# A hybrid attention and recurrence layer on eight cores: weight casts spread over the first stretch, transfers of SyncE issued nearer their use, and new durations for the planner

## The chip, the cores and the metric

The kernel runs on all 8 cores of one Trainium2 chip, one program on each core, without communication between cores. Time is device microseconds of the slowest core; lower is better. Each core has the engines PE (TensorE), DVE (VectorE), ACT (ScalarE), POOL (GpSimd) and SP (SyncE), and 16 DMA engines.

## The reference

One layer of a streaming encoder, on a prompt of 4 sequences of 8192 tokens and on 32 short samples with a cache of 2048 tokens.

```python
xn = rmsnorm(x, norm_mix_g)
proj = xn @ w_in                                # q latent | kv latent | k rope | rg_x | rg_gate
q = einsum(rmsnorm(c_q), w_uq); c_kv = rmsnorm(c_kv_raw)
s = (q_lat @ c_kv + q_rope @ k_rope) * SCALE    # mask: k_pos // 64 <= q_pos // 64
o_mla = softmax(s) @ c_kv  -> w_uv
xc = causal_dwconv(rg_x)                        # width 4
r, i = sigmoid(xc @ w_rg_a), sigmoid(xc @ w_rg_i)
h = linear_scan(a(r), sqrt(1 - a**2) * i * xc)
o_rg = h * gelu(rg_gate)
x = x + concat([o_mla, o_rg]) @ w_out
up = rmsnorm(x, norm_ffn_g) @ w_ffn_up          # 1024 -> 2 x 2816
upc = causal_dwconv(up)                         # width 3
x = x + (gelu(upc[..., :FF]) * upc[..., FF:]) @ w_ffn_down
y = rmsnorm(x, final_norm_g)                    # and the new caches and states
```

## The kernel before

Two cores share a prompt sequence. Each computes keys, values and the recurrence for all 8192 tokens (16 blocks of 512, 64 tiles of 128 tokens), and queries, attention, output projection and ConvFFN for its own 8 blocks (every second one). Each core also does four samples.

The work is written as threads, Python generators by engine and stage. X loads a token tile (`XT<-xp`, two buffers), squares it on ACT (L701), takes its inverse root on POOL (L710, L713), scales it on DVE (L720), transposes it on PE (L748) and writes `XNT` (L732). K makes the kv latents (L1060), transposes them (L1071), makes keys (L1087) and values (L1095), and stores them in DRAM as `kn_s` (from two buffers `KP`, copied by ACT L832 and DVE L968), `kr_s` and `vs_s` (from `VX`). Q makes queries. R is the recurrence, with weights `WR` that are loaded from DRAM for every block (L1330, L1333); behind each scan POOL copies the last state with L1427. S and V are attention (L1616, L1617, exponential L1627, L1684) on keys `KX` and values `VS` loaded from DRAM. F is the output projection (L1887), the up projection (L1908) and the down projection (L1927), each weight tile loaded into one of five buffers `WF` (L1757). T, G and H are the convolution and gate of the ConvFFN on ACT and DVE (L1962, L1981 to L2026).

The weights arrive in float32. POOL converts them once by DMA from DRAM to DRAM into bf16 copies: `wout_s` (8 transfers), `wup_s` (44) and `wdn_s` (24), in the text the 76 **casts**, all issued at L683 by the thread `W_gp`. The copies of the recurrence's weights, `wrgx_s` and `wrgg_s`, are made the same way, and so are the weights that stay on the chip (W_IN, W_UQX and others). In the kernel before, cast i may start when the squaring of a certain tile of X is done (tile 2 + i // 2 for the first 16, then one more tile per four casts), and when cast i - 16 has landed. The semaphores `L_cast` have 16 slots.

The order on each engine is made by `plan`: `forward` simulates all threads with the durations in `Stand` (microseconds, worked out from an instruction's form) and a model of two DMA lines, one for SP's transfers and one for POOL's; at each moment the ready step with the smallest priority is taken. `backward` works out the latest time of each step, which is the priority in the next round; the best of six rounds is written out. The chip then runs each engine's row in that fixed order, with semaphore waits only. POOL and SP issue their DMAs in order: an instruction or a DMA that waits for a semaphore holds everything behind it in its engine's row.

Of the kernel before, what the change touches and what calls it, by code (L numbers as in the profile page):

```python
# [26 lines left out]
NPAIR = 22  # L27
ND = 80
NACA = 6
VTAP = True  # L30
# [43 lines left out]

class Sig:
# [30 lines left out]
class Eng:  # L106
# [5 lines left out]

    def wait_ge(self, sem, value):
# [19 lines left out]
class Stand:  # L133


    def __init__(self, name):
        self.name = name
        self.e = self
        self.items = []
        self.request = None  # L140

    def take(self):
        out = (self.items, self.request)
        self.items, self.request = [], None
        return out
# [9 lines left out]
    def matmul(self, out, lhsT, rhs, start, stop, skip_group_check=False):  # L155
        return self.op(max(0.035, nfree(rhs) / 2400.0 + 0.003), 0.17)

    def transpose(self, out, in_, ident):
        return self.op(0.062, 0.19)

    def activation(self, out, in_, func, bias=None, scale=None, accum_out=None):
        ptr = sum(a is not None and not isinstance(a, (int, float)) for a in (bias, scale))
        d = 0.095 + nfree(in_) / 1200.0 + 0.093 * ptr + (0.19 if accum_out is not None else 0.0)
        return self.op(d, 0.09, table=SETS.get(func))

    def copy(self, out, in_):
        return self.op(0.1 + nfree(in_) / 1200.0, 0.09)

    def tensor_scalar(self, out, in0, scalar1, scalar2, op0, op1=None):
        if self.name == "pool":  # L170
            return self.op(0.25 + nfree(in0) * 0.0025)
        return self.op(0.14 + nfree(in0) * 0.00075)

    def scalar_tensor_tensor(self, out, in0, scalar, in1, op0, op1):
        return self.op(0.16 + nfree(in0) * 0.00108)

    def tensor_tensor(self, out, in0, in1, op):
        if self.name == "pool":
            return self.op(0.62 if op == ALU.pow else 0.25 + nfree(in0) * 0.0023)
        return self.op(0.15 + nfree(in0) * 0.00106)  # L180

    def tensor_copy(self, out, in_):
        if self.name == "pool":
            return self.op(0.3 + nfree(in_) * 0.0008)
        return self.op(0.15 + nfree(in_) * 0.0008)

    def reciprocal(self, out, in_):
        return self.op(0.1 + nfree(in_) * 0.0064)

    def tensor_tensor_scan(self, out, data0, data1, initial, op0, op1):  # L190
        return self.op(0.15 + nfree(data0) * 0.0022)

    def memset(self, ap, value):
        return self.op(0.15 + nfree(ap) * 0.001)
# [28 lines left out]
ROWS = ((4096, 320e3), (900, 280e3), (250, 210e3), (0, 60e3))  # L223
SHARE = dict(sp=0.33, pool=0.67)


ROUNDS = 6
# [10 lines left out]
def forward(threads, prio, commit):  # L238
# [21 lines left out]
    def ready(i):  # L260
        steps = threads[i][2]
        if at[i] == len(steps):
            return None
        _, items, request = steps[at[i]]
        if known[i] is None:
            t = 0.0
            own = set()
            for it in items:
                if not isinstance(it, tuple):
                    own.update(it.incs)  # L270
                elif it not in own:
                    v = done.get(it)
                    if v is None:
                        return None
                    t = max(t, v)
            known[i] = t
        t = known[i]
        if request is not None:
            best = None
            for o in request[1]:  # L280
                ts = [bank_time(b) for b in o]
                if None not in ts and (best is None or max(ts) < best):
                    best = max(ts)
            if best is None:
                return None
            t = max(t, best)
        return t

    while True:
# [11 lines left out]
        _, items, request = threads[i][2][at[i]]  # L301
# [37 lines left out]
    assert not left, [(e, n, [(s.name, k) for s, k in w], r) for e, n, w, r in left]  # L339
    return order, max(free.values()), given, before, log  # L340
# [46 lines left out]
def plan(programs, banks):  # L387
    threads = steps_of(programs)
    prio = [[x[0] for x in steps] for _, _, steps in threads]
    best = None  # L390
    for n in range(ROUNDS):
        got = forward(threads, prio, False)
        if best is None or got[1] < best[0]:
            best = (got[1], prio)
        late = backward(threads, got[4])
        prio = [[0.0] * len(steps) for _, _, steps in threads]
        for j, x in enumerate(got[4]):
            prio[x[0]][x[1]] = late[j]
    order, span, banks.given, banks.before, _ = forward(threads, best[1], True)
    return order, span  # L400


def build_program():
# [31 lines left out]
    w_up_d = din("w_up", [NPAIR, 2, 128, 8, 128])  # L435
# [121 lines left out]
    L_rgx, L_rgg, L_cast = sig("L_rgx", 4), sig("L_rgg", 4), sig("L_cast", 16)  # L557
# [43 lines left out]
    def C_gp(q):  # L601
# [33 lines left out]
        for c in range(4):  # L635
            q.wait_ge(*X_act.at("sq", c))
# [32 lines left out]
    def w_tile(kind, a, c, out, up, down):  # L669
        if kind == "u":  # L670
            return up[a, c].rearrange("p k n -> p (k n)")
# [5 lines left out]
    def W_gp(q):  # L677
        for i, x in enumerate(CASTS):
            t = 2 + i // 2 if i < 16 else 10 + (i - 16) // 4
            q.wait_ge(*X_act.at("sq", t))  # L680
            if i >= 16:
                q.wait_ge(*L_cast.at(*CASTS[i - 16]))
            q.e.dma_start(out=w_tile(*x, wout_s, wup_s, wdn_s), in_=w_tile(*x, w_out_d, w_up_d, w_dn_d)  # L683
                          ).then_inc(*L_cast.mark(*x))
            yield at_p(t // 4, (t % 4) * 0.1)
# [30 lines left out]
    def X_vec(q):  # L716
        for t in range(NTILE + 1):
# [94 lines left out]
    def K_scalar(q):  # L812
        for b in range(NBLK + 1):
# [404 lines left out]
    def Q_gp(q):  # L1218
        for k, s, t in q_tiles():
# [8 lines left out]
    def Q_vec(q):  # L1228
        for k, s, t in q_tiles():
# [110 lines left out]
    def R_scalar(q):  # L1340
        for b in range(NBLK + 1):
# [98 lines left out]
    def R_vec(q):  # L1440
        for b in range(NBLK + 1):
# [361 lines left out]
    def F_gp(q):  # L1803
        for k in range(NOWN):
# [14 lines left out]
    def F_vec(q):  # L1819
        q.wait_ge(*L_gfin.at())  # L1820
# [128 lines left out]
    def T_scalar(q):  # L1949
        for k in range(NOWN):  # L1950
# [20 lines left out]
    def T_vec(q):  # L1971
        for k in range(NOWN):
# [84 lines left out]
    def D_gp(q):  # L2057
        for c, nm, dim in ((0, "sq", D), (1, "qsq", NQ)):
# [8 lines left out]
    def D_vec(q):  # L2067
        q.wait_ge(*D_pool.at("r", 0))
# [211 lines left out]
    def E_vec(q):  # L2280
        q.wait_ge(*L_xd.at(1))
# [178 lines left out]
def _prep_inputs(inp):  # L2460
# [44 lines left out]
    shared["w_up"] = np.ascontiguousarray(w_up.reshape(8, 128, 2, NPAIR, 128).transpose(3, 2, 1, 0, 4))  # L2505
# [119 lines left out]
```

## Time and profile before

| | us |
|---|---|
| runs of the kernel before | 3134.8, 2833.46, 2845.75 (median 2845.75) |
| the profiled execution | 2823.59 |
| its span, slowest core (core 1) | 2822.5 |
| spans of the other cores | 2778.5 to 2819.5 |

The profiled execution is 22 us below the median. Its cores run at a mean granted TensorE clock of 0.954 to 0.961. Window times are counted from the start of core 1's span. One of the three runs, 3134.8 us, lies far above the others and is not used for differences.

### The profile page before, as it was taken

The numbers are of one execution on the slowest core, as the hardware profiler recorded it, in microseconds if no ns is written. First come the engines' busy times: TensorE is split into PE (matmuls) and PEld (weight loads), VectorE is DVE, ScalarE is ACT, GpSimd is POOL, SyncE is SP. The second block draws the span as 40 slices with busy tenths as digits, with TensorE's granted clock in tenths as the row PEclk, the third lists the DMA queues.
The fourth block names the chain that finished last, engine by engine and source line by source line (L and its number), as shares of the span: only waits on it lengthen the run. The fifth ranks groups of instructions, "written<-read, shape, count | busy, mean of one in ns | idle before, by whom it ended". The sixth has DMA issues, their size and how long they took to land.

```text
span 2822.5 us, 69997 instructions; the slowest of 8 cores (2778.5 to 2822.5 us)
## 1 busy us (share of the span) xinstructions
PE 2446.4 (87%) x22440; PEld 1526.2 (54%) x22440; DVE 1798.2 (64%) x3313; ACT 2040.4 (72%) x2876; POOL 460.4 (16%) x1187
## 2 busy tenths in 40 slices
PE   3465585899999899989999999999998899997876
PEld 2233342476557555755566555764565655575635
DVE  2465585867985697567855686459643356656584
ACT  1364384757986788779877999789997788886421
POOL 5224322203021101120102001020000111012000
PEclk7688798999999999999999999999999999999998
DMA  9848858757555655575557555575455766677633
GB/s 179 147 113 141 162 128 158 161 161 228 165 164 155 205 166 158 146 217 147 146 165 215 148 163 162 144 220 146 144 150 123 203 150 143 159 211 230 187 114 128
DMA packets 293113, 462.39 MB, mean 164 GB/s; under 512 B 47964, under 2 KB 131740, under 8 KB 292056
## 3 DMA queue, kind: packets, MB, share of 16 engines
q1 hardware_dynamic: 274760, 428.98, 54.1%
q0 software_dynamic: 18000, 28.94, 8.4%
q8 instruction: 193, 3.16, 0.5%
q14 instruction: 160, 1.31, 0.2%
HBM read 438.22 MB, written 70.00 MB: 180 GB/s over the span
## 4 chain that ended last, share of the span: by engine, by line
PE 64%; DMA 15%; issue 6%; ACT 6%; DVE 5%; SPq 3%; POOL 1%; DVEq 0%; ACTq 0%; POOLq 0%
PE PSA L1908 16%; PE PSA L1927 10%; PE PSA L1684 7%; PE PSA L1616 7%; PE PSA L1617 6%; PE PSA L1887 3%; PE PSA L1531 3%; DMA WF<-wout_s 2%; ACT PT L1627 2%; DMA kn_s<-KP 2%; PE PSA L1556 2%; DMA XT<-xp 2%; DMA CKVB<-cckv 1%; DMA wout_s<-w_out 1%; DMA y<-XMM 1%
## 5 line engine op out<-in xcount | busy, mean ns | idle before, releaser
L1627 ACT ACTIVATE PT<-PSA 128x1024 bf16<-128x1024 f32 (+2 forms) x1152 | 1105.6, 994 | 248.1 <-PE PSA L1617 238.2
L1908 PE MATMUL PSA<-XN2T,WF 128*128 128x512 bf16 x2816 | 679.5, 380 | 24.6 <-DVE ACB L1996 18.8
L1684 PEld LDWEIGHTS PSA<-VS,PT 128*128 128x128 bf16 x8832 | 419.6, 98 | 227.4 <-issue 33.9
L1616 PE MATMUL PSA<-QT,KX 128*128 128x512 bf16 (+1 forms) x1152 | 434.8, 378 | 80.3 <-ACT PT L1627 65.3
L1684 PE MATMUL PSA<-VS,PT 128*128 128x65 bf16 x8832 | 458.6, 195 | 14.3 <-DMA VS<-vs_s 9.6
L1617 PE MATMUL PSA<-QT,KX 128*128 128x512 bf16 (+2 forms) x1152 | 427.1, 371 | 0.0
L1908 PEld LDWEIGHTS PSA<-XN2T,WF 128*128 128x128 bf16 x2816 | 257.9, 98 | 307.0 <-issue 43.9
L1927 PE MATMUL PSA<-WF,HT 128*128 128x256 bf16 x2816 | 348.9, 275 | 11.7 <-DVE HT L2026 10.4
L1927 PEld LDWEIGHTS PSA<-WF,HT 128*128 128x128 bf16 x2816 | 271.2, 99 | 68.3 <-issue 13.0
L1616 PEld LDWEIGHTS PSA<-QT,KX 128*128 128x128 bf16 x1152 | 113.0, 98 | 163.9 <-issue 124.4
L1962 ACT ACTIVATE ACA<-PSA,CST 128x512 f32<-128x512 f32 x176 | 137.0, 781 | 86.5 <-PE PSA L1908 72.6
L1991 DVE SCALAR_TENSOR_TENSOR ACA<-PSA,CST,ACA 128x511 f32<-128x511 f32 x176 | 130.9, 744 | 65.0 <-ACT ACA L1962 61.6
L1981 DVE TENSOR_SCALAR ACB<-PSA,CST 128x512 f32<-128x512 f32 x176 | 141.6, 804 | 33.1 <-PE PSA L1908 31.9
L1531 PE MATMUL PSA<-XNT,WR 128*128 128x512 bf16 x512 | 132.4, 399 | 34.5 <-ACT KP L832 14.0
L1460 DVE SCALAR_TENSOR_TENSOR XC<-RX,CST,XC 128x512 f32<-128x512 f32 (+1 forms) x204 | 147.0, 721 | 8.7 <-DVE XC L1460 0.5
L1996 DVE SCALAR_TENSOR_TENSOR ACB<-PSA,CST,ACB 128x510 f32<-128x510 f32 x176 | 130.8, 743 | 8.1 <-DVE ACB L1991 0.5
L1996 DVE SCALAR_TENSOR_TENSOR ACA<-PSA,CST,ACA 128x510 f32<-128x510 f32 x176 | 130.7, 743 | 7.1
L1617 PEld LDWEIGHTS PSA<-QT,KX 128*128 128x128 bf16 x1152 | 113.3, 98 | 38.2 <-issue 0.3
L1991 DVE SCALAR_TENSOR_TENSOR ACB<-PSA,CST,ACB 128x511 f32<-128x511 f32 x176 | 130.8, 743 | 4.5
L2026 DVE TENSOR_TENSOR HT<-ACA,ACB 128x512 bf16<-128x512 f32 x176 | 120.5, 686 | 5.6 <-ACT ACA L2014 2.4
L701 ACT ACTIVATE XNP<-XT 128x1024 bf16<-128x1024 f32 x64 | 67.9, 1061 | 72.4 <-DMA XT<-xp 62.1
L2014 ACT ACTIVATE ACA<-ACA 128x512 f32<-128x512 f32 x176 | 96.8, 618 | 16.9 <-DVE ACA L2003 16.4
(306 smaller groups left out, 3538.1 us busy)
## 6 DMA issues: line engine op xcount, KB each, us to landing
WF<-wup_s SPq DMA_DIRECT2D x352, 256.0 KB, 3.1
WF<-wdn_s SPq DMA_DIRECT2D x160, 256.0 KB, 3.4
VS<-vs_s SPq DMA_DIRECT2D x288, 130.0 KB, 3.2
KX<-kn_s SPq DMA_DIRECT2D x288, 128.0 KB, 3.4
KX<-kr_s SPq DMA_DIRECT2D x288, 128.0 KB, 3.7
XT<-xp SPq DMA_DIRECT2D x64, 512.0 KB, 7.6
WR<-wrgx_s SPq DMA_DIRECT2D x68, 256.0 KB, 4.5
WF<-wout_s SPq DMA_DIRECT2D x64, 256.0 KB, 10.4
```

The costliest lines, as they stand in the source:

```text
L1460: q.e.scalar_tensor_tensor(out=x, in0=r_x(c, b)[:, :, j:j + L], scalar=w[:, j:j + 1], in1=x, op0=ALU.mult, op1=ALU.add).then_inc(*R_dve.ma ...
L1531: i = q.e.matmul(PS[p][:, 0:N], WR[w % 3][:, k, :], xs[:, k, :], start=k == 0, stop=k == 7)
L1616: q.e.matmul(PSP[p][:, 0:n0], KX[i % 3][:, tt * 128:(tt + 1) * 128], QT[:, h, l0:512], start=True, stop=True)
L1617: q.e.matmul(PSP[p][:, n0:n0 + n1], KX[i % 3][:, (tt + 1) * 128:(tt + 2) * 128], QT[:, h, l1:512], start=True, stop=True).then_inc(*A_qk.m ...
L1627: q.e.activation(out=PT[m % 3][:, 0:n0 + n1], in_=PSP[banks.of("s", k, h, u)][:, 0:n0 + n1], func=AF.Exp, scale=SCALE).then_inc(*A_act.mar ...
L1684: i_ = q.e.matmul(PS[a][:, s * 65:s * 65 + 65], PT[m % 3][:, o_:o_ + 128], VS[i % 3][:, 2 * u % 8 + x, :], start=(u, x, s) == (0, 0, 0), s ...
L1908: i = q.e.matmul(PS[p], WF[w % 5][:, c * 128:(c + 1) * 128], XN2T[:, c, :], start=c == 0, stop=c == 7)
L1927: i = q.e.matmul(PS[p][:, s % 2 * 256:s % 2 * 256 + 256], HT[:, j, s * 128:(s + 1) * 128], WF[w % 5][:, j % 4 * 256:j % 4 * 256 + 256], st ...
L1962: i = q.e.activation(out=ac_of(k, j, isb)[:], in_=PS[p], func=AF.Identity, scale=CST[:, C_FCW + ch * 3 + 2:C_FCW + ch * 3 + 3], bias=CST[: ...
L1981: i = q.e.tensor_scalar(out=ac[:], in0=PS[p], scalar1=CST[:, C_FCW + ch * 3 + 2:C_FCW + ch * 3 + 3], scalar2=CST[:, C_FCB + ch:C_FCB + ch ...
L1991: q.e.scalar_tensor_tensor(out=ac[:, 1:512], in0=PS[p][:, 0:511], scalar=CST[:, C_FCW + ch * 3 + 1:C_FCW + ch * 3 + 2], in1=ac[:, 1:512], ...
L1996: q.e.scalar_tensor_tensor(out=ac[:, 2:512], in0=PS[p][:, 0:510], scalar=CST[:, C_FCW + ch * 3:C_FCW + ch * 3 + 1], in1=ac[:, 2:512], op0= ...
```

## The change

- **Casts.** `not_before` gives a step of the plan an earliest time: cast i may not be planned before 45 + 2.6 i us (so the 76th at 240 us), in place of the wait for a squaring. It is a time of the plan only; no instruction waits for it on the chip. Cast i now waits on the chip for the landing of cast i - 4 instead of i - 16. The four copies `wrgg_s` are planned from 40, 45, 50 and 55 us on instead of behind the squarings 0 to 3.
- **Layout of `w_up`.** In DRAM, the float32 source is [128, 22, 2, 8, 128] instead of [22, 2, 128, 8, 128], so a tile is 128 rows of 4 KB with other tiles between them instead of one whole run. The bf16 copy is laid out as before.
- **SP.** From the second round of the plan on, a step of SP may not be planned earlier than 40 us ahead of its latest time (`hold`, `AHEAD`).
- **Durations.** Nearly all formulas in `Stand` are new, the DMA rates and the shares of the two lines too. Eight rounds instead of six.
- Some threads wait for the constants' load or fill ahead of their first step; each is one wait at the start.

```diff
-ROWS = ((4096, 320e3), (900, 280e3), (250, 210e3), (0, 60e3))
-SHARE = dict(sp=0.33, pool=0.67)
-ROUNDS = 6
+CAST0, CASTD, CASTN = 45, 2.6, 4
+ROWS = ((900, 275e3), (250, 210e3), (0, 60e3))
+SHARE = dict(sp=0.43, pool=0.57)
+ROUNDS = 8
+AHEAD = 40
     def matmul(self, out, lhsT, rhs, start, stop, skip_group_check=False):
-        return self.op(max(0.035, nfree(rhs) / 2400.0 + 0.003), 0.17)
+        return self.op(max(0.0295, nfree(rhs) / 2400.0 + 0.0025), 0.17)
...
     def tensor_scalar(self, out, in0, scalar1, scalar2, op0, op1=None):
-        return self.op(0.14 + nfree(in0) * 0.00075)
+        ptr = sum(a is not None and not isinstance(a, (int, float)) for a in (scalar1, scalar2))
+        return self.op(0.03 + nfree(in0) * (0.0006 if on_chip(in0) else 0.00125) + 0.06 * max(0, ptr - 1))
...
     def dma_start(self, out, in_, **kw):
...
-        rate = 130e3 if cast else next(r for n, r in ROWS if row >= n)
-        return self.op(0.36 if self.name == "sp" else 0.9, 0.0, nbytes(out) / rate)
+        rate = 125e3 if cast else next(r for n, r in ROWS if row >= n)
+        return self.op(0.36 if self.name == "sp" else 0.58, 0.0, nbytes(out) / rate)
...
     def W_gp(q):
         for i, x in enumerate(CASTS):
-            t = 2 + i // 2 if i < 16 else 10 + (i - 16) // 4
-            q.wait_ge(*X_act.at("sq", t))
-            if i >= 16:
-                q.wait_ge(*L_cast.at(*CASTS[i - 16]))
+            q.not_before(CAST0 + CASTD * i)
+            if i >= CASTN:
+                q.wait_ge(*L_cast.at(*CASTS[i - CASTN]))
...
+        hold = {}
         for j, x in enumerate(got[4]):
             prio[x[0]][x[1]] = late[j]
+            if x[2] == "sp":
+                hold[x[0], x[1]] = late[j] - AHEAD
```

In the orders below, lines of the changed file have other numbers than the same lines before. The first place is SP's row near the start. Before, the first five tiles of `WF<-wout_s`, each waiting for its cast, stand among the loads of X and ahead of the first stores of keys:

```order
L693 DMA XT<-xp 128x1024 [waits X_dve0] x2
L1757 DMA WF<-wout_s 128x1024 [waits L_cast0]
L1330 DMA WR<-wrgx_s 128x1024 [waits R_pe0,L_rgx3]
L1330 DMA WR<-wrgx_s 128x1024 [waits R_pe0]
L1757 DMA WF<-wout_s 128x1024 [waits L_cast1]
L1757 DMA WF<-wout_s 128x1024 [waits L_cast2]
L1757 DMA WF<-wout_s 128x1024 [waits L_cast3]
L779 DMA kr_s<-KTRR 64x512 [waits K_dve0]
L1757 DMA WF<-wout_s 128x1024 [waits L_cast4]
L784 DMA kn_s<-KP 128x512 [waits K_act0]
L784 DMA kn_s<-KP 128x512 [waits K_dve0]
L693 DMA XT<-xp 128x1024 [waits X_dve0]
```

The same place in the changed kernel (L712 is `XT<-xp`, L1353 is `WR<-wrgx_s`, L804 is `kn_s<-KP`):

```order
L712 DMA XT<-xp 128x1024 [waits X_dve0] x2
L1353 DMA WR<-wrgx_s 128x1024 [waits L_rgx2]
L712 DMA XT<-xp 128x1024 [waits X_dve0] x2
L1353 DMA WR<-wrgx_s 128x1024 [waits R_pe0,L_rgx3]
L799 DMA kr_s<-KTRR 64x512 [waits K_dve0]
L804 DMA kn_s<-KP 128x512 [waits K_act0]
L804 DMA kn_s<-KP 128x512 [waits K_dve0]
L804 DMA kn_s<-KP 128x512 [waits K_act0]
L1353 DMA WR<-wrgx_s 128x1024 [waits R_pe0]
```

The `WF<-wout_s` loads, and four 512 KB loads of X for the residual that stood ahead of this piece, have moved some 60 to 75 places on, behind the second block's stores of keys.

The second place is POOL's row where the casts of `w_up` go on. Before, six stand together (the third to eighth below), and the waits are for casts 16 back:

```order
L1412 COPY RX<-HRX 128x3
L1415 COPY HRX<-RX 128x3 [waits R_pool0,R_act0]
L683 DMA wup_s<-w_up 16x8192 [waits L_cast10]
L683 DMA wup_s<-w_up 16x8192 [waits L_cast11]
L683 DMA wup_s<-w_up 16x8192 [waits L_cast12]
L683 DMA wup_s<-w_up 16x8192 [waits L_cast13]
L683 DMA wup_s<-w_up 16x8192 [waits L_cast14]
L683 DMA wup_s<-w_up 16x8192 [waits L_cast15]
L908 MEMSET PTH 128x4x16 [waits K_act0]
L710 TENSOR_SCALAR STS<-STS 128x1 [waits X_act0]
L713 TENSOR_TENSOR STS<-STS,CON 128x1 [waits X_pool0]
```

In the changed kernel (L702 is the cast, L729 and L732 are L710 and L713 of before):

```order
L702 DMA wup_s<-w_up 128x1024 [waits L_cast3]
L702 DMA wup_s<-w_up 128x1024 [waits L_cast0]
L702 DMA wup_s<-w_up 128x1024 [waits L_cast1]
L729 TENSOR_SCALAR STS<-STS 128x1 [waits X_act0]
L732 TENSOR_TENSOR STS<-STS,CON 128x1 [waits X_pool0]
L1452 COPY HST<-RV 128x1 [waits R_dve0]
L702 DMA wup_s<-w_up 128x1024 [waits L_cast2]
L887 TENSOR_SCALAR STS<-STS 128x1 [waits K_act0]
```

Each cast now waits for the one four back, and the steps of the normalisations stand behind such waits. The casts' form is 128 rows in place of 16.

The third place is the end of the casts in POOL's row of the changed kernel. The copies L1452 (L1427 before) behind the scans are the 13th and the 14th:

```order
L1452 COPY HST<-RV 128x1 [waits R_dve0]
L702 DMA wdn_s<-w_dn 128x1024 [waits L_cast2]
L1452 COPY HST<-RV 128x1 [waits R_dve0]
L1437 COPY RX<-HRX 128x3
L1440 COPY HRX<-RX 128x3 [waits R_pool0,R_act0]
L702 DMA wdn_s<-w_dn 128x512 [waits L_cast3]
```

In the row before, the 13th and 14th of these copies are the first row below; 48 casts stand ahead of them and 28 behind:

```order
L1427 COPY HST<-RV 128x1 [waits R_dve0] x2
L1412 COPY RX<-HRX 128x3
L1415 COPY HRX<-RX 128x3 [waits R_pool0,R_act0]
L1412 COPY RX<-HRX 128x3
L1415 COPY HRX<-RX 128x3 [waits R_pool0,R_act0]
L710 TENSOR_SCALAR STS<-STS 128x1 [waits X_act0]
L713 TENSOR_TENSOR STS<-STS,CON 128x1 [waits X_pool0]
L683 DMA wup_s<-w_up 16x8192 [waits L_cast0]
```

The last cast has moved from behind the 18th of these copies to just behind the 14th.

## Rows read from the trace of the kernel before

**Rows 1.** The page: span, and busy time by engine.

```profile
span 2822.5 us, 69997 instructions; the slowest of 8 cores (2778.5 to 2822.5 us)
PE 2446.4 (87%) x22440; PEld 1526.2 (54%) x22440; DVE 1798.2 (64%) x3313; ACT 2040.4 (72%) x2876; POOL 460.4 (16%) x1187
```

**Rows 2.** Busy time by stretch: stretch, its length, engines, granted clock, DMA share, GB/s.

```profile
0.00:100.00 100.00, 31.94 (x191) 17.82 (x191) 25.77 (x48) 21.31 (x43) 37.31 (x90) 0.74 0.99 175
100.00:200.00 100.00, 60.02 (x369) 30.22 (x370) 63.40 (x116) 55.03 (x92) 31.49 (x72) 0.82 0.60 123
200.00:300.00 100.00, 56.67 (x468) 35.85 (x467) 50.86 (x102) 51.74 (x89) 37.83 (x83) 0.82 0.83 146
300.00:400.00 100.00, 76.46 (x511) 41.18 (x510) 70.21 (x119) 59.30 (x88) 21.44 (x50) 0.88 0.63 142
400.00:500.00 100.00, 62.75 (x428) 32.54 (x426) 64.31 (x107) 55.89 (x86) 35.34 (x76) 0.81 0.82 150
500.00:600.00 100.00, 92.19 (x670) 53.03 (x668) 84.53 (x145) 69.09 (x98) 16.19 (x43) 0.98 0.65 168
600.00:700.00 100.00, 93.82 (x893) 67.13 (x892) 64.58 (x109) 69.41 (x104) 22.10 (x51) 1.00 0.71 198
...
370.00:600.00 230.00, 183.16 (x1281) 99.26 (x1280) 176.48 (x298) 150.14 (x215) 54.13 (x125) 0.91 0.70 156
...
500.00:2700.00 2200.00, 2073.92 (x19953) 1316.47 (x19951) 1442.85 (x2677) 1776.08 (x2438) 291.27 (x808) 0.99 0.61 170
```

**Rows 3.** The same view, one stretch of 20 us.

```profile
440.00:460.00 20.00, 2.71 (x12) 0.97 (x10) 7.79 (x13) 1.46 (x3) 0.00 (x0) 0.69 1.02 197
```

**Rows 4.** Waits of PE, ACT and SP, 0 to 500 us: total, times, longest.

```profile
PE PSA L1095 <- ACT KP L832: 52.1, 3, 18.9
...
ACT KP L832 <- DMA kn_s<-KP: 75.7, 5, 22.3
ACT XNP L701 <- DMA XT<-xp: 58.9, 11, 13.9
...
SPq L116 <- DMA wout_s<-w_out: 30.6, 5, 17.8
```

**Rows 5.** The chain that ended last, two pieces: start, length, what.

```profile
56.37 35.58 DMA wout_s<-w_out
...
441.20 22.46 DMA kn_s<-KP
```

**Rows 6.** DMAs issued from 420 to 450 us: count, size, median us to landing.

```profile
wdn_s<-w_dn POOLq DMA_DIRECT2D x9, 256.0 KB, 20.8
XT<-xp SPq DMA_DIRECT2D x2, 512.0 KB, 23.9
...
kn_s<-KP SPq DMA_DIRECT2D x2, 128.0 KB, 18.9
```

**Rows 7.** The same, from 400 to 420 us.

```profile
wup_s<-w_up POOLq DMA_DIRECT2D x4, 256.0 KB, 9.2
...
XT<-xp SPq DMA_DIRECT2D x2, 512.0 KB, 11.5
```

**Rows 8.** From 330 to 400 us, no cast: SP's queue (MB, share), then one DMA.

```profile
q1 hardware_dynamic: 7469, 10.13, 49.7%
...
kn_s<-KP SPq DMA_DIRECT2D x3, 128.0 KB, 3.9
```

**Rows 9.** DMA queues of POOL (q0) and SP (q1), 0 to 370 us: packets, MB, share.

```profile
q0 software_dynamic: 5968, 17.93, 39.4%
q1 hardware_dynamic: 23687, 36.26, 38.8%
```

**Rows 10.** POOL in order of time: start, length, instruction.

```profile
369.65 2.27 POOL L1427 COPY HST<-RV 128x1 f32<-128x1 f32 x2 [20.69 <-DVE RV L1495]
...
495.28 2.80 POOL L683 DMA_DIRECT2D wdn_s<-w_dn  x5
```

**Rows 11.** One group of the page: count, busy us, mean ns of one, idle before.

```profile
L1981 DVE TENSOR_SCALAR ACB<-PSA,CST 128x512 f32<-128x512 f32 x176 | 141.6, 804 | 33.1 <-PE PSA L1908 31.9
```

More of the change, by code:

```diff
@@ L155, in matmul @@
     def matmul(self, out, lhsT, rhs, start, stop, skip_group_check=False):
-        return self.op(max(0.035, nfree(rhs) / 2400.0 + 0.003), 0.17)
+        return self.op(max(0.0295, nfree(rhs) / 2400.0 + 0.0025), 0.17)
     def transpose(self, out, in_, ident):
-        return self.op(0.062, 0.19)
+        return self.op(0.057, 0.19)
     def activation(self, out, in_, func, bias=None, scale=None, accum_out=None):
-        ptr = sum(a is not None and not isinstance(a, (int, float)) for a in (bias, scale))
@@ L163, in activation @@
-        d = 0.095 + nfree(in_) / 1200.0 + 0.093 * ptr + (0.19 if accum_out is not None else 0.0)
-        return self.op(d, 0.09, table=SETS.get(func))
+        ptr = sum(a is not None and not isinstance(a, (int, float)) for a in (bias, scale, accum_out))
+        d = 0.05 + nfree(in_) / 1200.0 + 0.093 * ptr + (0.043 if on_chip(in_) else 0.0)
+        return self.op(d, 0.18, table=SETS.get(func))
     def copy(self, out, in_):
-        return self.op(0.1 + nfree(in_) / 1200.0, 0.09)
+        return self.op(0.038 + nfree(in_) / 1200.0, 0.18)
@@ L235, in steps_of, with forward @@
     return threads
-def forward(threads, prio, commit):
+def forward(threads, prio, hold, commit):
     engines = sorted({e for e, _, _ in threads})
@@ L263, in ready @@
             return None
-        _, items, request = steps[at[i]]
+        _, items, request, t = steps[at[i]]
         if known[i] is None:
-            t = 0.0
+            t = max(t, hold.get((i, at[i]), 0.0))
             own = set()
@@ L338, in forward @@
             for th, n in zip(threads, at) if n < len(th[2])]
-    assert not left, [(e, n, [(s.name, k) for s, k in w], r) for e, n, w, r in left]
-    return order, max(free.values()), given, before, log
+    return order, 1e9 if left else max(free.values()), given, before, log
 def backward(threads, log):
@@ L389, in plan @@
     prio = [[x[0] for x in steps] for _, _, steps in threads]
+    hold = {}
     best = None
     for n in range(ROUNDS):
-        got = forward(threads, prio, False)
+        got = forward(threads, prio, hold, False)
+        if got[1] == 1e9:
+            break
         if best is None or got[1] < best[0]:
-            best = (got[1], prio)
+            best = (got[1], prio, hold)
         late = backward(threads, got[4])
         prio = [[0.0] * len(steps) for _, _, steps in threads]
+        hold = {}
         for j, x in enumerate(got[4]):
             prio[x[0]][x[1]] = late[j]
-    order, span, banks.given, banks.before, _ = forward(threads, best[1], True)
+            if x[2] == "sp":
+                hold[x[0], x[1]] = late[j] - AHEAD
+    order, span, banks.given, banks.before, _ = forward(threads, best[1], best[2], True)
     return order, span
@@ L1971, in T_vec @@
     def T_vec(q):
+        q.wait_ge(*L_cst.at())
         for k in range(NOWN):
```

57 lines of the change are left out of this document (39 added, 18 removed).

## The prediction

> **What bounds the kernel now.** I read the busy time by stretch first, since the page's average hides that this kernel has two parts [rows 1, 2]. From 500 to 2700 us PE is busy for 2073.9 of 2200 us at a granted clock of 0.99: PE sets the pace there, and 126 us are idle. In the first 500 us PE is busy for 287.8 us only (the sum of the five rows), 212 us are idle, and the granted clock is 0.74 to 0.88, so part of the busy time ran at the lower level of 1.2 GHz as well. Whatever this change brings must come mainly from that first part.
>
> What PE waits for there is in the waits [rows 4]. Its largest is 52.1 us in three pieces, for ACT's copy into `KP` (the values behind it stand in PE's row after the keys). That is only the last link: ACT's copy waited 75.7 us, in five pieces, for the store `kn_s<-KP` of the buffer it wants to fill. ACT also waited 58.9 us for loads of X. The chain has the same at two places [rows 5]: a store of keys that is under way for 22.46 us from 441 us on, and a `wout_s` cast for which SP stands until 92 us, with stores of keys behind it. During such a store PE is busy for 2.71 of 20 us, while the DMA engines are full [rows 3].
>
> Why the store is slow is in the DMAs by the time of their issue. Between 420 and 450 us nine full casts are issued, landing after 20.8 us, a load of X takes 23.9 us and a store of keys 18.9 us [rows 6]. Between 330 and 400 us no cast is issued, and the same store takes 3.9 us [rows 8]. From 400 to 420 us it is four casts of `w_up` and a first one of `w_dn`; there X takes 11.5 us and the four 9.2 us [rows 7]. SP's delay follows the depth of the backlog of casts, about 2.1 to 2.3 us for each one. The kernel therefore stalls four or five times for 15 to 20 us in the first part, once for each burst.
>
> **The casts, up to the last one.** The change caps the backlog at four and moves all casts forward. The order says how far: the last cast now stands right behind the 14th copy L1427 of POOL's row. In the trace those copies run at 369.7 us [rows 10], with 48 casts issued and 28 (24 full ones and 4 halves, so 26 in weight) to come. The question of this first term is when the changed kernel reaches that same point, with 26 casts' worth of DMA more. I add up DMA time. Up to 370 us the two queues took 78.2% of the 16 engines, 289 us [rows 9]: 146 us for 17.93 MB of POOL's queue (8.13 us for a MB) and 144 us for 36.26 MB of SP's (3.96). The 26 casts write 0.262 MB each, 55 us more at POOL's rate. That makes 344 us of DMA work. SP's rate without casts is lower, 34.8 us for 10.13 MB or 3.43 [rows 8], which would make its part 124 us and the sum 325 us. So the point can't come before about 325 us, whatever the order. With 344 us at a DMA share of 0.9 it comes at 382 us. I take 350 us, since the engines are full in the first 100 us (0.99, [rows 2]) and the casts will keep them near full from 45 us on: a gain of **20 us** (bounds: 45 us gained, 50 us lost; the loss belongs to the third rival below).
>
> What supports that PE can follow is SP's row. The five `WF<-wout_s` loads that waited for casts (30.6 us of SP's time [rows 4]) and four 512 KB loads of X now stand behind the second block's key stores, so the next loads of X and the first stores of keys no longer queue behind a cast. I give this no term of its own: it is what makes the 350 us reachable, and if it doesn't happen, the 382 us stand.
>
> **From the last cast on.** The stretch from 370 to 600 us of the trace has to be run after that point, now without a cast beside it. It has 46.8 us of idle PE and a clock of 0.91 [rows 2]. From 500 to 700 us, where the bursts have ended, 14.0 of 200 us are idle, 7%, at 0.98 and 1.00. At 7% the 230 us would have 16 us idle: 31 us saved. The clock would save up to 183.2 x (1 - 0.91/0.99) = 15 us of busy time; I take 11, since some low-clock time lies in the gaps already counted. Together **42 us**, bounds 30 and 50.
>
> **Durations, the hold of SP, and the rest.** The new durations reorder every engine's row for all 2822 us. The nearest row is DVE's first tap, which the old formula put at 0.52 us and the new at 0.73, and which the trace shows at 0.804 us from start to end [rows 11]; the plan of before believed DVE faster at this step, 176 times, than it is. A plan that is nearer to the chip should leave less of the 126 us of idle PE from 500 to 2700 us; one that holds SP's transfers back to 40 us ahead of their latest time can also find them late, as the static row knows no slip. The SP transfers of this part land in a few microseconds [rows 8], far less than 40, so I expect little harm. I take **8 us** gained; bounds 40 gained (a third of the idle time) and 50 lost. A cast of `w_up` in 128 rows in place of 16 I cost at nothing: the `w_dn` casts, with the same 4 KB rows, land after 20.8 us where nine are in the queue, 2.3 us for each, as the `w_up` casts with 9.2 us for four [rows 6, 7]; if they were a tenth slower, 44 of them would add 9 us to the first term. The early waits for constants stand at the threads' first steps, where their loads are long done or the step waited for them anyway: nothing.
>
> **Sum.** 20 + 42 + 8 = 70 us. The profiled execution took 2823.6 us, so 2754 us; set against the median of 2845.75 us, 22 us above it, the forecast is **2776 us**, 2.5% less. A difference within 2%, 57 us, can't be told from no change by much, so the forecast lies just beyond it.
>
> **The rule that speaks against it.** With four or five casts in the queue X lands after 11.5 us, with nine after 23.9 us [rows 6, 7]: depth counts. The Trainium skill, page "DMA: Bandwidth & Descriptors", section "Queues, rings and completion order", says that each DMA engine takes turns between its queues, a packet of descriptors from one and then from the other. By that rule a transfer of SP shares the engine with the casts and does not wait for their backlog, so a cap on the backlog would not shorten it. The rows disagree as far as they go, and the first rival has what it would mean here.
>
> **Rival 1: depth doesn't matter, presence does.** SP's transfers then are slow whenever any cast is in the queue, now without a break from 45 us to the last cast. Each block of keys has two rounds of stores through two buffers; the blocks 1 to 3 in this stretch would each pay some 15 us more than the 3.9 us of [rows 8], which is what the bursts cost already. The first term is then nought or negative (-10), the second stays whole, as the casts are gone: 42 - 10 + 8 = 40, so 2806 us. For it: X beside four casts still takes 11.5 us. Against it: the doubling with depth. Chance 0.15.
>
> **Rival 2: another wait comes next.** The first part is also a chain (X, norm on POOL, transposition, keys, recurrence) through single buffers such as `XNT`. Between 100 and 200 us the DMA share is only 0.60 and PE still idles for 40 us at a clock of 0.82 [rows 2]. If the chain sets the pace, only half of the second term is left: 2825 us. Chance 0.2.
>
> **Rival 3, slower: POOL stands in front of its casts.** Cast i waits in POOL's row for cast i - 4, and the inverse roots of X, K and Q stand behind it. The plan's pace of 2.6 us asks that a cast land within 4 x 2.6 = 10.4 us. At [rows 7]'s 9.2 us it holds. At 20.8 us [rows 6] a cast goes every 5.2 us, and the 76th is issued at 45 + 76 x 5.2 = 440 us: 70 us behind 370, a loss of 70 against the gain of 42. From a landing of about 17 us on (45 + 76 x 4.25 = 368 us, where the first term is nought) the casts set the pace of everything. Full loss, with the plan's order hurt too: 2845.75 + 70 - 42 = 2874 us. Chance 0.08.
>
> **Rival 4: the plan is much better.** A third of the 126 us goes, and the last cast comes at 325 us: 45 + 45 + 40 = 130 us, 2716 us. Chance 0.09. That the change doesn't space the casts at all is part of all these cases: 45 + 2.6 i is a time of the plan, and in POOL's row up to eight casts still stand together; on the chip only the cap of four spaces them.
>
> **How the numbers follow.** The forecast case, 2750 to 2800 us, has a chance of 0.48; rivals 1 to 4 have 0.15, 0.20, 0.08 and 0.09. The range takes in all but half of rival 3 and a little of rival 4: 2716 to 2845 us, the upper end from the 50 us that the orders may cost after 500 us together with a first term of nought. Faster by over 2% is below 2789 us: most of the forecast case (0.40), rival 4 and a little of rival 1, 0.53. Slower by over 2% is rival 3's upper end alone, with some of the 50 us: 0.07. Within 2% is the rest, 0.40.
>
> **What would show it.** In the profile of the changed kernel the last cast should be issued near 350 us, and the 14th copy behind a scan just before it; no wait for `KP` over 12 us; loads of X at 7 to 12 us while casts run; PE busy for over 93% from the last cast on, at a clock of 0.97 or more. The sum fails if POOL shows long waits ahead of its casts (rival 3), if PE's first 350 us look as starved as now with a DMA share of 0.6 (rival 2), or if the idle time of PE from 500 to 2700 us, per 100 us, is above 5.7.

## The result, and the profile after

The changed kernel takes 2796.8 us (median of 4 runs, 2788.55 to 2804.92), the kernel before 2836.1 us in the same sessions (median of three). Runs in which one half of the chip went at a lower clock, the 3134.8 us among them, are left out of all medians and ratios here. The ratio is 0.9853, with a 95% interval of 0.9808 to 0.9899: 1.5% faster, within 2%. Forecast were 2776 us and 2.5%, in a range of 2716 to 2845. The profiled execution took 2796.83 us, against a forecast of 2754 for the profile; so the profiles differ by 27 us, where the sum had 70.

The page of the changed kernel, which answers to [rows 1]:

```profile
span 2795.8 us, 69592 instructions; the slowest of 8 cores (2755.3 to 2795.8 us)
PE 2413.5 (86%) x22058; PEld 1523.9 (55%) x22440; DVE 1805.6 (65%) x3313; ACT 2043.0 (73%) x2878; POOL 455.6 (16%) x1187
```

The count of PE is 382 short of PEld's: so many matmul records are missing from this trace, 1.7% of them, and PE's busy time is too low by about as much. Comparisons of PE's progress below therefore go by the weight loads, which are complete. Busy time by stretch, answering to [rows 2], with the same columns:

```profile
0.00:100.00 100.00, 40.82 (x258) 24.01 (x261) 40.69 (x69) 31.00 (x64) 41.92 (x104) 0.83 0.97 151
100.00:200.00 100.00, 52.09 (x260) 23.40 (x263) 46.70 (x87) 40.97 (x65) 30.62 (x76) 0.71 0.92 135
200.00:300.00 100.00, 56.47 (x444) 33.16 (x451) 55.07 (x109) 54.76 (x92) 37.52 (x82) 0.80 0.94 152
300.00:400.00 100.00, 53.20 (x355) 32.57 (x363) 46.58 (x81) 39.45 (x60) 24.17 (x54) 0.73 0.87 163
400.00:500.00 100.00, 87.42 (x638) 47.08 (x646) 94.94 (x158) 87.17 (x127) 22.49 (x55) 0.98 0.53 147
...
370.00:600.00 230.00, 205.82 (x1542) 120.14 (x1569) 198.12 (x336) 170.62 (x245) 42.15 (x108) 0.98 0.58 157
...
500.00:2700.00 2200.00, 2053.89 (x19637) 1316.16 (x19985) 1465.82 (x2712) 1774.97 (x2443) 293.47 (x808) 0.99 0.63 171
```

The picture of the start is turned over. Before, PE's stalls lay in bursts up to 500 us; now the DMA share is 0.97, 0.92, 0.94 and 0.87 without a pause up to 400 us, and PE is starved without a pause, at a granted clock of 0.71 to 0.83. In exchange the stretch from 400 us on is good (0.98). From 100 to 200 us PE loads 263 weights where it loaded 370.

The waits from 0 to 500 us (total, times, longest), answering to [rows 4]:

```profile
POOL wup_s L702 <- DMA wup_s<-w_up: 71.1, 21, 12.5
DVE KP L989 <- DMA kn_s<-KP: 57.9, 4, 17.3
ACT KP L853 <- DMA kn_s<-KP: 56.2, 4, 16.9
ACT XNP L720 <- DMA XT<-xp: 55.1, 8, 23.0
...
POOL wout_s L702 <- DMA wout_s<-w_out: 22.9, 4, 10.8
...
POOL wdn_s L702 <- DMA wdn_s<-w_dn: 18.3, 7, 3.6
```

The wait of ACT for the key store has only gone from 75.7 to 56.2 us, its longest from 22.3 to 16.9. New is POOL, which stands 112.3 us ahead of its casts in these three rows (71.1 + 22.9 + 18.3), and 3.3 us more in a fourth. The chain that ended last has the key store and also casts, at which POOL stood (start, length):

```profile
131.73 19.57 DMA kn_s<-KP
...
193.12 19.18 DMA wup_s<-w_up
...
243.84 18.07 DMA wup_s<-w_up
...
335.65 20.08 DMA kn_s<-KP
```

What such a store does to PE is in the instructions in order of time, with the idle time and its releaser in brackets. ACT's copy waits for a store, and PE for ACT's copy:

```profile
149.80 0.59 ACT L853 CAST KP<-PSA 128x512 bf16<-128x512 f32 x1 [16.89 <-DMA kn_s<-KP]
150.53 1.87 PE L1116 MATMUL PSA<-W_UV,KTC 128*128 128x512 bf16 x4 [14.06 <-ACT KP L853]
```

The last casts in POOL's row, answering to [rows 10]:

```profile
375.71 0.52 POOL L702 DMA_DIRECT2D wdn_s<-w_dn  x1
376.23 0.79 POOL L1452 COPY HST<-RV 128x1 f32<-128x1 f32 x1
377.82 0.52 POOL L702 DMA_DIRECT2D wdn_s<-w_dn  x1 [0.30 <-issue]
```

The last cast is issued at 378 us, where the prediction had 350. The DMAs issued from 60 to 400 us (share of the queues; then count, KB, median us to landing), the changed kernel first and the kernel before second:

```profile
q0 software_dynamic: 11376, 20.19, 51.7%
q1 hardware_dynamic: 21027, 29.36, 40.0%
wup_s<-w_up POOLq DMA_DIRECT2D x44, 256.0 KB, 13.0
XT<-xp SPq DMA_DIRECT2D x12, 512.0 KB, 15.0
kn_s<-KP SPq DMA_DIRECT2D x16, 128.0 KB, 14.3
```

```profile
q0 software_dynamic: 2802, 13.25, 32.0%
q1 hardware_dynamic: 23703, 34.18, 39.8%
...
wup_s<-w_up POOLq DMA_DIRECT2D x40, 256.0 KB, 10.9
XT<-xp SPq DMA_DIRECT2D x13, 512.0 KB, 10.1
...
kn_s<-KP SPq DMA_DIRECT2D x16, 128.0 KB, 2.9
```

Casts took 20 more points of the engines, and SP's queue moved 29.36 MB in the time in which it had moved 34.18. The median store of keys went from 2.9 to 14.3 us: before, most of the sixteen fell between the bursts, now none does.

**How far PE is.** The next table is worked out: for each core the matmul work, in us at full clock by the plan's durations, is added up along PE's row, and the time at which a given amount is reached is read from the weight loads (median of the 8 cores, one profiled execution each). 158.6 and 328.1 us of work are what the kernel before had done at 370 and 600 us; 2306 is nearly all.

```
kernel                    158.6   328.1    1700    2306   ratio to before (95%)
before                    370.0   600.1  2060.4  2782.9
changed                   409.0   596.9  2037.0  2772.1   0.9853 [0.9808, 0.9899]
changed, again            397.9   586.3  2027.7  2751.9   0.9884 [0.9862, 0.9906]
1 no hold                 387.6   574.5  2010.1  2744.4   0.9866 [0.9813, 0.9918]
2 old cast times          362.0   578.4  2013.4  2749.7   0.9854 [0.9812, 0.9897]
3 durations alone         360.9   569.5  2012.7  2746.5   0.9851 [0.9810, 0.9893]
5 old durations           397.0   591.3  2042.2  2770.5   0.9973 [0.9944, 1.0003]
none                      367.9   589.2  2051.0  2777.4   0.9947 [0.9927, 0.9967]
POOL, SP, DMA only        371.4   595.2  2031.4  2748.4   0.9897 [0.9866, 0.9927]
DVE only                                                  0.9950 [0.9917, 0.9982]
ACT only                                                  1.0103 [1.0025, 1.0181]
cap 16                    403.6   591.3  2037.9  2754.4   0.9925 [0.9903, 0.9948]
casts every 6 us          330.1   539.8  2007.4  2715.8   0.9792 [0.9712, 0.9873]
casts every 6, no hold                                    0.9813 [0.9777, 0.9849]
```

The changed kernel reaches the work of 370 us 39 us later than before, and the work of 600 us 3 us earlier. By 1700 us of work it is 23 us ahead, at the end 11 by the median core and 27 by the slowest one, which makes the time. Its repetition is 28 us behind at the first mark and 14 ahead at the second, so the loss at the start is 28 to 39 us by these two profiles. The row of the kernel before is from the first chip alone; on the chips of the other rows its time was up to 20 us less, so the late columns are compared by the ratios.

### The profile page after: what moved, and what is told of

The parts are those of the page before. It is cut to its first block, busy times and chain, and to the rows that moved or that the text cites. A ratio compares the mean times of both kernels' runs of the same rounds, so it can differ in the third digit from the quotient of the medians.

```text
span 2795.8 us, 69592 instructions; the slowest of 8 cores (2755.3 to 2795.8 us)
## 1 busy us (share of the span) xinstructions
PE 2413.5 (86%) x22058; PEld 1523.9 (55%) x22440; DVE 1805.6 (65%) x3313; ACT 2043.0 (73%) x2878; POOL 455.6 (16%) x1187
## 4 chain that ended last, share of the span: by engine, by line
PE 59%; DMA 15%; issue 8%; DVE 8%; ACT 5%; SPq 2%; POOL 1%; another core or an unknown queue 1%; DVEq 0%; ACTq 0%; POOLq 0%
PE PSA L1936 14%; PE PSA L1955 10%; PE PSA L1643 7%; PE PSA L1710 7%; PE PSA L1642 6%; PE PSA L1915 4%; PE PSA L1557 2%; DMA CKVB<-cckv 2%; ACT PT L1653 2%; DMA kn_s<-KP 2%; DMA wup_s<-w_up 2%; DMA WF<-wout_s 1%; PE PSA L1582 1%; DMA vs_s<-VX 1%; DVE ACB L2026 1%
## 5 line engine op out<-in xcount | busy, mean ns | idle before, releaser
L1936 PE MATMUL PSA<-XN2T,WF 128*128 128x512 bf16 x2726 | 664.9, 379 | 30.7 <-DVE ACB L2026 14.0
L1642 PE MATMUL PSA<-QT,KX 128*128 128x512 bf16 (+1 forms) x947 | 355.8, 376 | 50.7 <-ACT PT L1653 43.0
L1991 ACT ACTIVATE ACA<-PSA,CST 128x512 f32<-128x512 f32 x176 | 138.1, 785 | 72.7 <-PE PSA L1936 71.1
L2021 DVE SCALAR_TENSOR_TENSOR ACA<-PSA,CST,ACA 128x511 f32<-128x511 f32 x176 | 131.1, 745 | 92.8 <-ACT ACA L1991 92.1
```

Of the source, the lines that this page charges most:

```text
L1642: q.e.matmul(PSP[p][:, 0:n0], KX[i % 3][:, tt * 128:(tt + 1) * 128], QT[:, h, l0:512], start=True, stop=True)
L1936: i = q.e.matmul(PS[p], WF[w % 5][:, c * 128:(c + 1) * 128], XN2T[:, c, :], start=c == 0, stop=c == 7)
L1991: i = q.e.activation(out=ac_of(k, j, isb)[:], in_=PS[p], func=AF.Identity, scale=CST[:, C_FCW + ch * 3 + 2:C_FCW + ch * 3 + 3], bias=CST[: ...
L2021: q.e.scalar_tensor_tensor(out=ac[:, 1:512], in0=PS[p][:, 0:511], scalar=CST[:, C_FCW + ch * 3 + 1:C_FCW + ch * 3 + 2], in1=ac[:, 1:512], ...
```

## The experiments

They ran in three batches, each on one chip. The kernel before took 2822.2, 2817.7 and 2816.0 us there, so kernels are compared by ratio, and in microseconds only within a batch. All edits are to the changed kernel.

**First batch: which part carries the gain.** Two kernels take a part of the change back, one keeps the durations alone, and one keeps everything but them.

Without the hold of SP's transfers:

```
-            if x[2] == "sp":
-                hold[x[0], x[1]] = late[j] - AHEAD
```

> The changed kernel without the hold that keeps SP's steps within 40 us of their latest time. If the hold brings part of the gain (the five loads of wout_s and four of X go ahead of the first key stores again), 10 to 20 us slower than the changed kernel; if it costs nothing and brings nothing, within 8 us.

With the casts and the copies `wrgg_s` at the times of before and up to 16 casts under way; the layout of `w_up`, the hold and the durations stay new:

```
-CAST0, CASTD, CASTN = 45, 2.6, 4
+CAST0, CASTD, CASTN = 45, 2.6, 16
...
-            q.not_before(CAST0 + CASTD * i)
+            t = 2 + i // 2 if i < 16 else 10 + (i - 16) // 4
+            q.wait_ge(*X_act.at("sq", t))
...
-            yield 0.0
+            yield at_p(t // 4, (t % 4) * 0.1)
```

> The changed kernel with the old timing of the casts and of the copies of w_rgg, 16 under way; layout of w_up, hold and durations stay new. Theory P: no more than 8 us from the changed kernel (2797), since the last traces reach the same amount of matmul work at 570 us. Theory C: 30 us or more slower than the changed kernel, 2827 or above.

The durations alone: the two edits above together, and the old layout of `w_up`:

```
-    w_up_d = din("w_up", [128, NPAIR, 2, 8, 128])
+    w_up_d = din("w_up", [NPAIR, 2, 128, 8, 128])
```

> The changed kernel with the old casts (behind the squarings, 16 under way), the old layout of w_up and no hold of SP: only the new durations, the DMA rates and eight rounds of planning are left. Theory P (the gain lies in the plan after 500 us): about 2800 us against 2841 before, ratio 0.985 to 0.99. Theory C (the casts bring it): within 8 us of before, ratio 0.997 to 1.003.

Everything but the durations, here some of the lines:

```
-        return self.op(max(0.0295, nfree(rhs) / 2400.0 + 0.0025), 0.17)
+        return self.op(max(0.035, nfree(rhs) / 2400.0 + 0.003), 0.17)
...
-ROWS = ((900, 275e3), (250, 210e3), (0, 60e3))
-SHARE = dict(sp=0.43, pool=0.57)
+ROWS = ((4096, 320e3), (900, 280e3), (250, 210e3), (0, 60e3))
+SHARE = dict(sp=0.33, pool=0.67)
```

> The changed kernel planned with the old durations, DMA rates and shares; casts, layout and hold stay new. Theory P: near before, 2830 to 2845 us. Theory C: near the changed kernel, 2790 to 2805 us.

Measured were, in this order, 2784.0, 2778.9, 2776.7 and 2812.1 us. With the durations alone (and, with them, the eight rounds and the early waits) the whole gain is there (0.9851), though the rule for the casts is the old one; without the durations nothing clear is left (0.9973, the interval takes in 1). By ratio the last three came out as theory P had it, but not by place, since it put the gain after 500 us; the first came out as if the hold cost nothing and brought nothing. Neither the hold nor the times of the casts makes a difference in the whole that these intervals can tell; the layout was never taken back by itself. The stretches of the kernel with the durations alone show where its gain lies:

```profile
0.00:500.00 500.00, 311.09 (x2121) 167.64 (x2122) 301.34 (x532) 264.87 (x426) 164.75 (x381) 0.85 0.83 159
500.00:2700.00 2200.00, 2078.78 (x19943) 1311.67 (x19941) 1466.95 (x2721) 1767.13 (x2435) 300.51 (x800) 0.99 0.61 170
```

PE does 311.1 us in the first 500, where before did 287.8 (the sum of the five rows in [rows 2]) and the changed kernel 290.0. Its bursts of casts are still there: ACT waits for `KP` longer than in the changed kernel, up to 25.9 us at a time, and yet the whole is no slower.

```profile
ACT KP L852 <- DMA kn_s<-KP: 74.5, 5, 25.9
```

So a stall of the key store, however long, isn't by itself a measure of the time: PE has other work when the plan has put it there.

**Second batch: which durations.** All four have the casts, layout and missing hold of the kernel with the durations alone, and the old durations on every engine but those named; what they share is eight rounds of planning and the early waits for constants.

```
-            stand = Stand(eng)
+            stand = (Stand if eng in () else Old)(eng)
```

> Durations alone, but with every duration, DMA rate and share old again: what is left of the change is eight rounds of planning and the early waits for constants, so another order from the same numbers. If any other order may come out 1% better or worse (theory N, noise of the planner), it differs from before by up to 1.5%; if the new durations are the cause (theory P), within 8 us of before, ratio 0.997 to 1.003.

The same with `('dve',)`:

> As the run before in this list, but DVE's durations new. If the first tap (0.52 us planned, about 0.72 from start to start) is what the old plan had wrong, this alone gives 20 to 40 us, ratio 0.986 to 0.993. If it takes all engines together, under 10 us.

With `('act',)`:

> As f_none, but ACT's durations new (an exponential of 1024 planned at 0.90 and not 0.95 us, and twice the latency behind it). If the latency of the scores' way over ACT to PE is what mattered, 20 to 40 us gained; if DVE is the cause, within 8 us of before.

With `('pool', 'sp')`, and with them the rates and shares of the DMAs:

> As f_none, but the durations of POOL and SP, the DMA rates and the shares of the two lines new. The first 500 us depend on these most, so if the gain of the durations comes from there, 10 to 20 us; theory P, by which it comes from the stretch after 500 us, gives within 8 us of before.

Measured were, in this order, 2804.0, 2803.5, 2845.3 and 2788.3 us. Rounds and early waits alone give 0.5% (0.9947), where theory P had expected nothing. DVE's durations add nothing to that. ACT's alone cost 1.6 points, from three runs, where a gain or nothing was expected: a plan with one engine right and its partners wrong can be worse than one that is wrong everywhere. Those of POOL, SP and the DMAs bring 0.5 points more, 15.7 us, within the 10 to 20 expected for a gain from the first 500 us; the intervals meet at 0.9927. By the table of PE's work, though, this kernel is no further at 600 us than the one with none (595.2 and 589.2 us). A difference by PE's waits for loads of weights, from 500 to 2700 us, was looked for in the kernel with none of them (first) and in this one (second):

```profile
PE PSA L1967 <- DMA WF<-wout_s: 13.8, 6, 4.1
```

```profile
PE PSA L1967 <- DMA WF<-wout_s: 6.0, 4, 1.8
PE PSA L1988 <- DMA WF<-wup_s: 2.6, 3, 1.4
PE PSA L2007 <- DMA WF<-wdn_s: 1.2, 1, 1.2
```

13.8 us against 9.8 is 4 us of a difference of 15.7, so most of it came another way. The parts don't add up to the 1.5% of all durations together; the remaining half point, which these intervals hardly tell from nothing, would need PE's too, or all at once; which of the figures matters stays open.

**Third batch: pace or depth.** The same kernel again, and two in which one number is changed: 16 under way instead of four, or a cast planned every 6 us instead of 2.6. The last kernel has the pace of 6 us without the hold.

> The changed kernel itself once more, on the chip of this list, for comparison: ratio to before 0.985, as in its first timing (0.981 to 0.990).

```
-CAST0, CASTD, CASTN = 45, 2.6, 4
+CAST0, CASTD, CASTN = 45, 2.6, 16
```

> The changed kernel with 16 casts under way and not four, at the same planned times. If the depth of the backlog is what slows SP's transfers, the stores of keys take over 20 us each and the kernel is 15 us or more slower than the changed one; if the DMA engines' total work sets the pace, within 8 us.

```
-CAST0, CASTD, CASTN = 45, 2.6, 4
+CAST0, CASTD, CASTN = 45, 6.0, 4
```

> The changed kernel with the casts planned 6.0 us apart and not 2.6, from 45 to 495 us, still four under way. Theory Z (the casts' DMA work costs the same wherever it stands in the first 500 us): within 10 us of the changed kernel. Theory R (at 2.6 us apart the casts starve SP's transfers; a slower pace leaves them room): 15 us or more faster, PE's work of 125 us done by 320 us and not by 360.

> As the run before in this list (casts 6.0 us apart, four under way), and without the hold of SP. If the hold matters in neither direction, within 8 us of it; theory R gives 15 us or more over the changed kernel here too, and this would be the fastest version.

The same kernel took 2781.2 us, the cap of 16 2793.4, and the pace of 6 us 2747.4: 34 us less, the fastest kernel of this study. Three of its runs took 2740 to 2748 us and one 2780, those of the changed kernel 2776 to 2787; the two ratios' intervals just touch (0.9873 and 0.9862). Theory R had expected 15 us or more. The one without the hold stands at 0.9813, from two runs only, 2756 and 2767 us; its intervals and those of the kernel with the hold overlap, so the hold again makes no difference that shows, and its PE too reaches the work of 370 us by about 330. The DMAs issued from 60 to 400 us, with the cap of 16 first and with the pace of 6 us second:

```profile
q0 software_dynamic: 11376, 20.19, 50.1%
q1 hardware_dynamic: 21211, 29.83, 40.3%
...
wup_s<-w_up POOLq DMA_DIRECT2D x44, 256.0 KB, 17.0
XT<-xp SPq DMA_DIRECT2D x12, 512.0 KB, 12.5
kn_s<-KP SPq DMA_DIRECT2D x16, 128.0 KB, 15.0
```

```profile
q1 hardware_dynamic: 25350, 37.84, 44.7%
q0 software_dynamic: 6912, 12.59, 30.6%
...
wup_s<-w_up POOLq DMA_DIRECT2D x37, 256.0 KB, 8.3
XT<-xp SPq DMA_DIRECT2D x16, 512.0 KB, 6.1
...
kn_s<-KP SPq DMA_DIRECT2D x18, 128.0 KB, 9.1
```

With up to 16 casts under way in place of four the key store takes 15.0 us against 14.3, and X 12.5 against 15.0; what grows is the casts' own landing, 17.0 us against 13.0. So neither of the two expectations held: the stores do not take over 20 us, and the kernel is 12 us slower, between the 8 of one and the 15 of the other, with intervals that just overlap (0.9903 and 0.9906). With the pace of 6 us casts write 12.59 MB in this stretch and not 20.19, and all three fall: SP's queue moves 37.84 MB instead of 29.36. POOL has one wait for a cast left from 0 to 500 us, of 3.3 us, and X hardly any (10.7 us in seven, from 55.1):

```profile
ACT KP L853 <- DMA kn_s<-KP: 51.1, 4, 14.7
...
ACT XNP L720 <- DMA XT<-xp: 10.7, 7, 3.1
```

PE follows; these are the stretches of the kernel with the pace of 6 us:

```profile
300.00:400.00 100.00, 89.48 (x679) 51.37 (x676) 83.64 (x137) 74.81 (x109) 32.60 (x72) 0.97 0.81 179
...
0.00:500.00 500.00, 344.54 (x2362) 185.25 (x2363) 338.95 (x599) 292.62 (x466) 167.58 (x388) 0.88 0.78 157
```

Its last cast is issued at 599 us, over 200 us later than in the changed kernel and 100 later than before, and PE has done 344.5 us in the first 500. At the closer pace the casts did not buy time in this kernel but cost it, as far as two intervals that just touch can say.

## Why the prediction was right and wrong

**What bounds the kernel** was read rightly: PE from 500 us on, and before that a start in which X and the key stores wait on the DMA engines.

**The first term failed** (20 us of gain; its lower bound was a loss of 50). The work that the kernel before had done at 370 us stands at 409 in the changed one: 39 us lost, 28 in the repetition. The kernel with the old cast times and everything else new has it at 362, so it is the new times of the casts that cost this. Two steps of the term were wrong. The first is the marker: "the changed kernel reaches that same point" was read from POOL's 14th copy. That copy comes at 376 us, 26 us after the 350 of the forecast and 7 after the 369.7 of before, so by the marker itself the gain was already gone; and PE's row isn't tied to it: at 370 us PE had done 135 us of work and not 158.6. A place in one engine's row tells nothing of how far another has come. The second is the step "the casts will keep them near full from 45 us on", which was entered as a gain. The engines were busy for about the time of the sum (55.3% and 38.4% up to 370 us, 347 us, against 344), but that agreement is luck: in it they moved 54.6 MB, where the sum had 61. A MB cost 8.6 us on POOL's queue and 4.6 on SP's, not 8.13 and 3.96, and SP's queue got the less: 30.92 MB by 370 us where before had 36.26 [rows 9]. The rows that say so were there: a cast writes 0.262 MB and takes 2.13 us of all engines at the prediction's 8.13 us for a MB, which is 82% of 2.6 us, and SP's queue wants 39% besides [rows 9]. The two together ask for 1.2 times what there is, and this one division would have put the sign of the term in doubt. These two rows support it, q0 and q1 of the changed kernel from 0 to 370 us:

```profile
q0 software_dynamic: 13824, 23.70, 55.3%
q1 hardware_dynamic: 20707, 30.92, 38.4%
```

**The second term held**: the work of the 230 us from 370 to 600 takes 187.9 us (409.0 to 596.9), 42 us less, as the sum had it, with 24 us idle and a clock of 0.98 from 370 to 600 us. With the first term it comes to 3 us, where 62 were forecast. The kernel with the casts, layout and hold but the old durations has nearly the same: 27 us lost, 36 won back, and a ratio that can't be told from 1. The other way round, the durations alone, with their casts still running there, take 208.6 us for this work and win 21.5. So not all of the 42 us need be the casts' absence, to which the sum gave them. Moving the casts shifted the stall; it didn't remove it.

**The third term was mis-sized**: 8 us, with bounds of 50 lost and 40 gained. The kernel with the durations alone has all of the 1.5%, some 42 us of 2822. The bound of 40 was drawn from PE's idle time after 500 us, but by the table of PE's work 31 of this kernel's 36 us are won by the work of 600 us. The term was priced by where the old plan was known to be wrong (a DVE step that alone, as the second batch shows, brings nothing) and in the wrong stretch. In the changed kernel PE idles 6.6 us of each 100 from 500 to 2700 us by its rows, but 348 of 19985 matmul records are missing there, 1.7%, so the mark of 5.7 can't be judged by it.

The layout of `w_up`, in the same term, was rightly costed at nothing (the last section has the rows).

**What this makes of the number.** Three terms were forecast at 20, 42 and 8 us and came out, in the profile, at 39 lost, 42 gained and, by the slowest core, 24 gained after the work of 600 us (8 by the median core). The time lay in the range because the loss at the start was partly made up by durations that had been priced far too low: that is luck, and not the working. Set from the 2836.1 us of the result in place of 2845.75, the same sum would have given 2766 us.

**The rivals.** The first, that presence and not depth makes SP's transfers slow, is what happened to the key stores: every group is slow as long as casts run (14.3 us, at a depth of at most four), and a cap of 16 changes them by 0.7 us. The Trainium skill, page "DMA: Bandwidth & Descriptors", section "Queues, rings and completion order", on which that rival drew, has an engine take turns between its queues, and the runs agree so far: the depth lengthens the casts' own queue, 13.0 to 17.0 us. Its price was too kind, 10 us of loss against 28 to 39. With the pace of 6 us the key store takes 9.1 us and X 6.1, still under a cap of four; whether that is the casts' smaller share of the engines or the gaps between them, the runs don't tell apart. The doubling of X with depth in [rows 6, 7], on which the forecast rested, didn't return: X took 15.0 us at a depth of at most four and 12.5 at up to 16. Depth may have some price of its own, 12 us between the cap of 16 and the changed kernel; through what isn't settled, though ACT waits longer for key stores there (85.2 us in four against 41.5 in the repetition and 56.2 in the first profile). In [rows 6, 7] themselves the "2.1 to 2.3 us for each" cast holds for the casts and the key store; X, at 23.9 us beside nine, is at 2.7.

The third rival's mechanism appeared as well. POOL stood 116 us ahead of its casts, whose landing of 13.0 us is beyond the 10.4 that the pace asks and below the 17 at which it was to decide; it didn't decide the time, since with the cap of 16, where these waits are all but gone, the kernel is no faster. How much of the 39 us it made isn't told apart: in the first profile four pieces of casts make 57 us of the chain that ended last, in the repetition one of 10. The second (half of the second term gone) and the fourth didn't occur. The signs named ahead fell this way: last cast at 378 instead of 350 us; waits for `KP` up to 17.3 instead of under 12; X at 15.0 instead of 7 to 12; PE's stretch from the last cast on at 0.98, as forecast, but busy for 89.5% by its records (1.7% of them are missing), not 93.

**What stays open.** From 2100 to 2200 us PE is busy for 74.6 us in the changed kernel, and 78.8 in its repetition, against 92.1 before; by the table it loses there what it had gained between 600 and 1700 us, in part. Seven of the eight profiles of kernels planned with the new durations of every engine have this dip (74.6 to 84.3 us, and 86.7 with the cap of 16); the six with the old durations or the new ones of some engines don't (87.9 to 92.1). So it goes with the full set of durations and not with the hold or the times of the casts; through which order wasn't tried. How much of the durations' gain is a plan that is nearer to the chip, and how much any other order would have brought, is also open: with no new duration at all the kernel was already 0.5% faster.

## What to carry to other kernels

Before moving transfers to an earlier time, divide: the DMA time that one of them takes by the time between two of them, plus the share that the other queues already have. At 1.2 the transfers on the critical path paid for it here, with four casts under way as with up to 16; at 2.13 / 6 + 0.39 = 0.75 they paid much less (X landed in 6.1 us and not in 15.0). So spread such casts over the time that their first use leaves (here planned every 6 us and issued up to 599, not every 2.6 and up to 378); only these two paces were tried. And to follow a change through a kernel whose order moves, count the bounding engine's own work against time; a marker on another engine misleads.

## What the runs showed of the hardware

The granted clock fell with the gaps and rose with their end: 0.71 in the stretch from 100 to 200 us in which PE was busy for 52 of 100 us, 0.98 at 87. A source of `w_up` in 128 rows of 4 KB makes many more packets, but costs no more DMA time. This is POOL's queue from 60 to 400 us with the new layout (kernel 2) and with the old (kernel 3), both with the casts at the times of before:

```profile
q0 software_dynamic: 7881, 14.35, 34.0%
```

```profile
q0 software_dynamic: 3453, 15.26, 37.7%
```

34.0% of 340 us for 14.35 MB is 8.1 us for a MB, and 37.7% for 15.26 MB is 8.4.

The DMA time that a MB of SP's queue took grew with the casts beside it: 3.4 us without a cast [rows 8], 4.0 in the kernel before (39.8% of 340 us for 34.18 MB) and with the pace of 6 us (44.7% for 37.84 MB), 4.6 in the changed kernel (40.0% for 29.36 MB).
